# Branch tiles with one half multiplied in full fp32 instead of in hi and lo parts

**Profiler page.** How to read it: one execution, slowest core, us unless ns; L and a number is a source line. 1 busy time by engine, 2 the same in 40 slices (tenths; PEclk the granted TensorE clock), 3 DMA queues, 4 the chain that set the end, 5 groups by cost and what they waited for, 6 DMA issues and landing times.

```text
span 680.6 us, 13634 instructions; the slowest of 8 cores (672.4 to 680.6 us)
## 1 busy us (share of the span) xinstructions
PE 644.1 (95%) x5268; PEld 535.5 (79%) x5268; DVE 531.8 (78%) x767; ACT 412.4 (61%) x734; POOL 268.9 (40%) x234
## 2 busy tenths in 40 slices
PE   4999999999999999999999999999999999888994
PEld 3876777754444899999889997888888999788994
DVE  4978877854757438545999989999889989998885
ACT  6523344666556436435644468778879877776771
POOL 0145452202000123000234369989877426563342
PEclk9899999999999999899999999999999998998887
DMA  8932122437433566665753698887999899889971
GB/s 252 290 117 64 61 63 63 135 124 213 111 109 94 159 213 222 213 176 167 247 183 131 199 301 301 254 271 255 261 308 314 286 326 304 288 297 307 319 254 67
DMA packets 44224, 141.51 MB, mean 208 GB/s; under 512 B 5132, under 2 KB 10124, under 8 KB 44032
## 3 DMA queue, kind: packets, MB, share of 16 engines
q1 hardware_dynamic: 44016, 140.62, 65.0%
q10 hardware_dynamic: 144, 0.02, 0.0%
HBM read 137.80 MB, written 2.82 MB: 207 GB/s over the span
## 4 chain that ended last, share of the span: by engine, by line
PE 47%; POOL 17%; issue 15%; DVE 12%; ACT 4%; DMA 4%; POOLq 0%; DVEq 0%; SPq 0%; ACTq 0%
PE banks L579 15%; PE banks L589 7%; PE banks L665 7%; PE banks L486 7%; POOL s L1659 5%; POOL bias L1658 5%; DVE low L1192 3%; POOL mb L1603 3%; PE banks L630 2%; DMA raw<-in_w_tiles 2%; PE banks L624 2%; POOL yw L1599 2%; DMA raw<-in_x_slab 1%; DMA raw<-in_x_pre 1%; DVE qe L1413 1%
## 5 line engine op out<-in xcount | busy, mean ns | idle before, releaser
L1192 DVE TENSOR_TENSOR low<-raw,parts 128x1024 bf16<-128x1024 f32 (+1 forms) x232 | 292.3, 1283 | 69.4 <-ACT parts L956 68.0
L956 ACT ACTIVATE parts<-raw 128x1024 fp32r<-128x1024 f32 (+1 forms) x246 | 253.7, 1046 | 115.4 <-PE banks L589 40.6
L579 PE MATMUL banks<-u_own,parts 128*128 128x272 f32 x1216 | 174.9, 295 | 3.6 <-DVE gate L1314 1.9
L579 PEld LDWEIGHTS banks<-u_own,parts 128*128 128x128 f32 x1216 | 157.7, 189 | 16.9 <-DVE gate L1314 7.1
L589 PE MATMUL banks<-u_b,low 128*128 128x136 bf16 x1216 | 89.0, 224 | 2.4 <-DVE low L1192 2.3
L589 PEld LDWEIGHTS banks<-u_b,low 128*128 128x128 bf16 x1216 | 72.4, 98 | 8.7 <-DVE low L1192 3.7
L486 PE MATMUL banks<-wk_hi,parts 128*128 128x512 f32 x220 | 74.3, 409 | 0.4 <-DVE wk_lo L1186 0.3
L665 PE MATMUL banks<-kd_hi,parts 128*128 128x512 f32 x112 | 64.5, 576 | 3.1 <-DVE ku L1303 2.7
L486 PEld LDWEIGHTS banks<-wk_hi,parts 128*128 128x128 f32 x220 | 42.5, 193 | 15.8 <-issue 4.2
L1671 POOL TENSOR_TENSOR sq<-raw 128x1024 f32<-128x1024 f32 x10 | 24.9, 2487 | 72.0 <-DVE red L1198 72.0
L1659 POOL COPY s<-nsink 68x1 f32<-68x1 f32 x32 | 47.8, 1494 | 0.5
(11 more groups left out here) (230 smaller groups left out, 1012.8 us busy)
## 6 DMA issues: line engine op xcount, KB each, us to landing
raw<-in_w_tiles SPq DMA_DIRECT2D x216, 512.0 KB, 5.3
raw<-in_x_pre SPq DMA_DIRECT2D x14, 512.0 KB, 5.6
raw<-in_x_slab SPq DMA_DIRECT2D x16, 448.0 KB, 4.1
raw<-in_w_gk SPq DMA_DIRECT2D x8, 512.0 KB, 11.0
xu_oth<-in_x_oth SPq DMA_DIRECT2D x1, 1472.0 KB, 10.9
xu_own<-in_x_own SPq DMA_DIRECT2D x1, 1088.0 KB, 10.8
x_res<-in_x_own SPq DMA_DIRECT2D x1, 1088.0 KB, 8.6
out_y<-o_out SPq DMA_DIRECT2D x3, 272.0 KB, 2.4
```

The costliest lines, as they stand in the source:

```text
L579: ins = pe.matmul(out[:, 0:2 * OWN], hi[slot][:, k], flat(ut[:, h * HK + k]), start=first and k == 0, stop=False)
L956: act.activation(flat(hi[slot][:])[:, 0:n], raw[RAW_AT[i]][:, 0:n], ACT.Copy).then_inc(s_hi, 1)
L1192: dve.tensor_tensor(flat(low_place)[:, 0:n], raw[RAW_AT[i]][:, 0:n], flat(hi[slot][:])[:, 0:n].bitcast(f32), ALU.subtract).then_inc(s_lo, 1)
```

**Timings so far.**

| | before |
|---|---|
| median of 3 runs | 678.75 us (675.89 to 679.10) |
| profiled execution, its own time | 682.39 us |
| its span, slowest core (core 5) | 680.6 us (the cores: 672.4 to 680.6) |
| TensorE / VectorE / ScalarE / GpSimd busy | 644.1 / 531.8 / 412.4 / 268.9 us |
| mean granted TensorE clock of the cores | 0.970 to 0.982 |
| gate stage, branch stage, output stage end at about | 556, 614, 669 us |

**Reference program.**

```python
y_a = (oa * silu(za)) @ w_branch_attn            # 1024 -> 2048
y_g = (og * silu(zg)) @ w_branch_gla             # 1024 -> 2048
merged = sigmoid(ga + b_a) * y_a + sigmoid(gg + b_g) * y_g
h = h + rms_norm(merged @ w_out, norm_post)      # 2048 -> 2048
```

**Patch.** In the branch tiles 0, 3, 6, 9, 12 and 15 (`WHOLE`) the piece of the linear attention's half is not split: ScalarE and VectorE skip it, it takes no hi and low buffer, and TensorE multiplies the `raw` piece as it was loaded by the unsplit input `og`, in float32, into the same bank. The first four of the eight products are summed in the first 136 columns, the others in the next 136, so that the sum into `yb` stays as it is. The `raw` buffer is then freed by TensorE (`s_whole`) instead of VectorE, and counts of split pieces replace item numbers in the waits. In these tiles both pieces are handled ahead of the engines' other steps, since the first needs nothing.

```diff
+WHOLE = {ITEMS_OF[AT["branch"] + _m][0]: _n for _n, _m in enumerate(range(0, N_OUT, 3))}
+SPLIT_COUNT = list(accumulate(_i not in WHOLE for _i in range(len(ITEMS))))
 for _i, _it in enumerate(ITEMS):
-    if _it[0] != "wk":
+    if _it[0] != "wk" and _i not in WHOLE:
...
-            return 1 if tau > AT["kv"] and n == 2 else n
+            return 1 if tau > AT["kv"] and n == 2 and ITEMS_OF[tau][0] not in WHOLE else n
...
-            eng.wait_ge(s_lo, i + 1)
+            eng.wait_ge(s_lo, SPLIT_COUNT[i])
...
-                if before >= 0:
+                if before in WHOLE:
+                    sp.wait_ge(s_whole, WHOLE[before] + 1)
+                elif before >= 0:
                     wait_item(sp, before)
...
-                pe.wait_ge(s_hi, i + 1)
+                pe.wait_ge(s_hi, SPLIT_COUNT[i])
...
+            def whole_products(out, i):
+
+                pe.wait_ge(s_raw[RAW_AT[i]], 16 * RAW_COUNT[i])
+                for k in range(HK):
+                    part = k * 2 // HK
+                    ins = pe.matmul(out[:, part * OWN:(part + 1) * OWN], raw[RAW_AT[i]][:, k * P:(k + 1) * P], og[:, k],
+                                    start=k * 2 % HK == 0, stop=k * 2 % HK == HK - 2)
+                return ins
...
+                    if i in WHOLE:
+                        whole_products(bank[pair_bank(m) + 1], i).then_inc(s_whole, 1)
+                        continue
                     hi_products(bank[pair_bank(m) + 1 - h], i, h, ag, True)
                 for h, i in enumerate(ITEMS_OF[s]):
+                    if i in WHOLE:
+                        continue
...
             def hi_part(i):
+                if i in WHOLE:
+                    return
...
             def lo_part(i):
+                if i in WHOLE:
+                    return
```

More of the change, by code:

```diff
@@ L16 @@
 from contextlib import ExitStack
+from itertools import accumulate
 CORES = 8
@@ L314, in build_trunk @@
         s_used = sem("split_pieces_used")
+        s_whole = sem("whole_pieces_used")
         s_norm, s_lrw, s_const, s_cl = sem("norm_weights_loaded"), sem("lr_weights_loaded"), sem("constants_loaded"), sem("cache_loaded")
@@ L959, in hi_part @@
                 if it[0] == "slab":
-                    act.wait_ge(s_hi, i + 1)
+                    act.wait_ge(s_hi, SPLIT_COUNT[i])
                     act.activation(flat(x_b[slot])[:, 0:n], flat(hi[slot][:])[:, 0:n].bitcast(f32), ACT.Copy).then_inc(s_xb, 1)
@@ L1179, in lo_part @@
             def lo_part(i):
+                if i in WHOLE:
+                    return
                 it = ITEMS[i]
-                dve.wait_ge(s_hi, i + 1)
+                dve.wait_ge(s_hi, SPLIT_COUNT[i])
                 if it[0] == "wk":
```

**Forecast.** The prediction took TensorE to bound the first four branch tiles and VectorE the other eleven. It summed 678.75 - 3.8 (VectorE's tiles) + 0.6 (first tiles) + 1.5 (lower clock) to about 677.0 us, range 672.0 to 682.0 us.

**After the run.** Run time went down by 0.54%.

| | before | after |
|---|---|---|
| median of 16 runs each | 677.23 us | 674.28 us |
| ratio, 95% interval | 1 | 0.9946 [0.9933, 0.9958] |
| profiled execution, its own time | 682.39 us | 674.68 us |
| span of the slowest core | 680.6 us (core 5) | 672.9 us (core 7) |
| VectorE / ScalarE / TensorE busy | 531.8 / 412.4 / 644.1 us | 520.4 / 406.7 / 637.6 us |

By the ratio the kernel is 0.54% faster, 3.7 us of 677.2; its interval runs from 2.8 to 4.5 us, and the two medians lie 2.95 us apart. One execution of each kernel (740.98 and 700.15 us) was in a slower state of the chip and is left out of the ratio. The two profiled executions lie 7.7 us apart, so the pair shows more than the change gave; the last experiment says why.

The account below looks back on a forecast made before the run.

Parts of the forecast that it names:

- the prediction's mechanism: Middle of the branch stage: VectorE sets 3.72 us per tile; one low part less saves it about 1.6 us per changed tile.
- Three tiles take 10.1 us, set by TensorE: Branch stage, eleven tiles that VectorE sets: TensorE would need 10.1 us per three tiles, against 11.2 us before; 3.8 us gained.
- the term for VectorE, 9.5 us: Branch stage: VectorE would need about 9.5 us per three tiles, 3 x 3.72 - 1.6.
- The price of the fp32 products: Changed branch tiles: eight fp32 products of 136 columns take about 2.0 us, so TensorE gains about 0.4 us of work per tile.
- The first four tiles, which TensorE sets, lose 0.6 us: Start of the branch stage: TensorE is busy throughout there, so its added work costs 0.6 us.
- 1.5 us of the gain go back to a lower clock: Branch or output stage: TensorE without pauses gets a clock of only 0.86, which takes back about 1.5 us.
- the sentence on the other side: Branch stage wholly TensorE-bound at 0.86, 60 us instead of 57.6, raw buffers freed later delay loads: about 682.3 us.
- the sum without the term for the clock: Branch stage: 3.8 us gained in eleven tiles, 0.6 us lost in the first four, without the 1.5 us for the clock.

Follow-up runs that it names:

- the last experiment: The kernel before, run and profiled again with nothing changed, to see its granted clock in more executions: 677.59 us, ratio 1.0000 [0.9985, 1.0015].

**Why the prediction was right in its direction and mechanism, and wrong in three of its steps.**

The prediction was 677.0 us, a gain of 1.75 us from a time before of 678.75; measured were 3.7 us (ratio 0.9946 [0.9933, 0.9958]), about twice that. Over 0.5% faster had been given a chance of 0.34, less than the 0.44 for a change within 0.5%.

**The main cause.** The gain is the work that VectorE and ScalarE no longer do in the branch stage. With TensorE's fp32 products kept, but the parts made again, in the old order of steps and read by nobody, the kernel took 678.26 us, a ratio of 1.000, and VectorE was busy 14.00 of 14 us as before. The branch stage itself went from 57.5 to 54.3 us on average over the cores, 3.2 of the 3.7 us. This was the prediction's mechanism: VectorE set the pace of 3.72 us per tile, and a low part less per three tiles frees it.

**"Three tiles take 10.1 us, set by TensorE": the time was right and the engine was wrong.** Groups that no load delayed took 10.2 us. But with TensorE's shorter products of before in place of the fp32 ones, and the raw buffer freed as soon as it was loaded, they also took 10.2 us. The waits in the trace show a chain through VectorE, GpSimd and ScalarE instead: VectorE's sum of a tile, GpSimd's two steps on it, ScalarE's split of the result, and behind that, in ScalarE's order, the hi part that VectorE waits for. So the term for VectorE, 9.5 us, was mis-sized, and that the time came out was partly luck. Its low parts fell by more than the 1.6 us assumed, from 9.7 to 7.4 us per three tiles (1.80 + 2.36 + 3.23, in a group without late loads), but it got waits of 0.36 and 0.50 us and a split of the sum that took 0.65 instead of 0.28 us.

**The price of the fp32 products: right.** Estimated were 2.0 us for eight, 0.4 us more per changed tile. In the trace eight take 1.82 to 1.87 us until the next product starts, and a changed tile 3.36 us where TensorE has no pause, against 3.01: 0.35 us more. That the estimate came so near owes something to rounding: the row that it was scaled from, 1.10 us for 512 columns, gives 0.29 us for 136 and 2.3 us for eight, not 0.25 and 2.0.

**"The first four tiles, which TensorE sets, lose 0.6 us": they did lose, about 0.4 us.** In the unchanged kernel, at a clock of 1.00, TensorE did the first three tiles in 9.04 us without a pause; with the change they took 9.42 to 9.73 us over the cores. Behind them TensorE's longer work cost no measurable time: the whole kernel took 671.99 us with fp32 products and 672.55 us with the hi and low products of before, both with the raw buffer freed as soon as it was loaded.

**"1.5 us of the gain go back to a lower clock": this did not happen.** It was read from one execution, whose clock of 0.86 in two stretches was not the kernel's habit: in ten further executions of the unchanged kernel the clock, averaged over the cores, was 0.991 to 0.993, and the branch stage took 57.5 us at 1.00, hardly less than the 57.7 us of the first execution. Even in that one a TensorE without pauses was not always slowed: it was busy 16.00 of 16 us from 540 to 556 us, at a clock of 1.00. Nor was the 0.86 a mix of 2.4 and 1.2 GHz: it is made of stretches at 1.00 and at 0.81. With the change the clock was 1.00 in every stretch of the branch stage on the slowest core.

What the clock did change went the other way. At the change from the branch to the output stage it fell to 0.50 for 3.4 us or more on seven of the eight cores of the unchanged kernel, profiled again, and on five of the changed kernel's; output stages with the fall took 52.0 us in the changed kernel, those without 50.4. In both profiles, and in that of the kernel with the parts made again, the cores with the fall are exactly those with a mean clock of 0.992 or less. Over the executions that the ratios count, that was the case for 61 of 80 cores of the unchanged kernel, 34 of 120 of the changed one, and 55 of 80 with the parts made again and the fp32 products kept. So a further part of the gain, 0.7 us in the mean of the output stages (52.1 to 51.4), goes with the rarer fall, and that with the relief of VectorE and ScalarE, not with the fp32 products.

**The longer hold of the raw buffer, which stood only in the sentence on the other side, is the largest price of the change.** The low part used to free the buffer before TensorE needed the tile; now TensorE frees it 2.1 us after the tile's start. Six loads waited for that, up to 4.8 us, the queue behind them too, and ScalarE then waited 2.8 to 7.0 us for pieces. Freeing the buffer as soon as it is loaded, with fp32 products on other weights, gave 671.99 us (0.9916 [0.9896, 0.9937]): about 2 us of gain are lost to the hold, an amount that is not sharp, as this interval overlaps that of the change. A hold of 2.8 us instead of 2.1, in a kernel with the hi and low products of before, took the gain away altogether (676.84 us, 0.9994), and freeing the buffer early there gave 672.55 us.

So the sum without the term for the clock, a gain of 3.2 us, lies near the measured 3.7 partly by chance. With the buffer freed early the branch stage gained 4.3 us (57.5 to 53.2), more than the sum's 3.2; the hold took 1.1 us of that back (54.3), and the output stage, where the sum had no gain, gave 0.7. Whether the hold also brings on the fall of the clock stays open: with the buffer freed early no core of the profiled execution had it, but over six executions 9 of 48 cores had a mean clock of 0.992 or less, not far from 34 of 120.

**What to carry to other kernels.**

Where a stage is bound by the engine that prepares operands, a costlier form of the product on an engine with slack can pay, but ask what the preparing step also did: here it freed the load buffer, and a consumer that reads the raw piece frees it later, with the whole in-order queue behind it. Take the pace after a change from the chain through all engines, not from the busiest engine's sum alone. And before a term of a sum is built on a clock or a stretch of one execution, see whether its time lies near the median of the runs: this one lay 3.6 us above the median of three runs and 5.2 us above that of sixteen.

**What the runs showed of the hardware.**

- **VectorE and GpSimd slow each other.** In a changed tile of the changed kernel (core 7), a low part (128x1024 float32 to bf16) that began at 585.85 us took 1.80 us while GpSimd worked on the sum, and one at 594.83 us took 1.23 us with GpSimd idle; GpSimd's add of 128x136 took 1.34 us from 586.64 us, beside that first low part, and 0.47 us from 588.94 us, with VectorE idle for all but its first 0.07 us. The Trainium skill, SBUF — State Buffer, "SBUF: two separate sides", says that VectorE with two SBUF inputs and a GpSimd operation that reads SBUF take a shared pair of ports in turn, each blocking the other for a whole instruction; the trace agrees: the low part ends at 587.65 us, and the add that had begun at 586.64 ends 0.33 us after that.
- **The clock can fall behind a stretch with pauses, and does so on some cores only.** On core 7 of the changed kernel TensorE was busy for 2.48 of 4 us at the change of stages, and in the next 4 us, in the middle of dense work, the granted clock was 0.57 in the mean, mostly the 1.2 GHz level:

```profile
core 7: us, PE busy (x) PEld busy (x) DVE busy (x) ACT busy (x) POOL busy (x), PEclk, DMA share, GB/s
606.00:610.00 4.00, 3.53 (x34) 3.29 (x32) 3.53 (x6) 2.06 (x5) 3.04 (x4) 1.00 1.01 317
610.00:614.00 4.00, 2.48 (x20) 2.04 (x17) 2.01 (x4) 1.71 (x7) 1.54 (x3) 1.00 1.00 315
614.00:618.00 4.00, 3.87 (x26) 3.77 (x27) 3.15 (x4) 3.74 (x4) 0.00 (x0) 0.57 1.00 337
618.00:622.00 4.00, 4.00 (x42) 3.88 (x42) 2.75 (x4) 2.29 (x3) 0.00 (x0) 1.00 0.99 329
```

  Core 0 had the same step, with 2.37 of 4 us busy, and its clock stayed at 1.00:

```profile
604.00:608.00 4.00, 2.37 (x16) 1.93 (x15) 2.08 (x4) 1.72 (x7) 1.23 (x2) 1.00 1.00 336
608.00:612.00 4.00, 4.00 (x50) 3.90 (x49) 3.38 (x3) 3.62 (x5) 0.00 (x0) 1.00 1.02 296
```

  On all eight cores the longest pauses there were 0.92 and 0.73 us, give or take 0.01; five had the fall, three did not. So these rows do not tell which pauses bring it on. The Trainium skill, TensorE: Matmul & The Clock Gate, "What's actually happening", says that a gate lets the full clock through or half of it, by how busy TensorE has been; core 7 agrees in the order of the events, while core 0 shows that the same pauses need not end in a fall.
- **In one execution the clock stood at 0.81 for 8 to 28 us at a time.** That was the first profiled execution of the unchanged kernel, on all its cores; on core 5 every 2 us from 560 to 574 us show 0.81, with TensorE busy throughout, so that it is neither of the two levels nor a mix that changes from stretch to stretch. The profiles of the six other executions, the unchanged kernel's second one among them, show it nowhere.

```profile
core 5: us, PE busy (x) PEld busy (x) DVE busy (x) ACT busy (x) POOL busy (x), PEclk, DMA share, GB/s
564.00:566.00 2.00, 2.00 (x24) 1.94 (x23) 1.63 (x3) 0.91 (x3) 1.83 (x3) 0.81 0.98 287
566.00:568.00 2.00, 2.00 (x18) 2.00 (x16) 1.48 (x3) 2.00 (x5) 0.47 (x1) 0.81 1.02 330
```

- **An fp32 product of 136 columns costs about 0.23 us.** In a changed tile on core 7, eight of them (16 records) took 1.87 us from their start to that of the next product (585.78 to 587.65 us); eight of 272 columns in fp32r took 1.09 us (to 588.74), and eight of 136 in bf16 0.45 us (to 589.19).
